# A first projection from a transposed input with split first blocks, new orders in attention, and a last store in two halves

## The diff under test

Four things change. (1) The host passes x transposed, and the first gain transposed. They are loaded first; VectorE scales tile 0 and GpSimd tile 1, in halves of four blocks of 128, and each half is split without any transpose on TensorE. The plain x is loaded later, for the sums of squares and the residual. Blocks 0 and 1 of layer 0 are rounded and split in halves, and block 0 is also loaded in halves. (2) TensorE starts with eight matmuls on the masks, whose results are not used, and then multiplies blocks 0, 1 and 2 of layer 0 for both tiles in turn; the order through the rest of layer 0's attention is new. (3) In both layers some `project` steps stand ahead of low parts on VectorE, and a few steps of TensorE's order in layer 1 move. (4) The last update of x and the store of tile 1 are made in two halves.

```diff
+            def load_first(half):
+
+                m, k, nk, col, n = BLOCKS[0]
+                k = half * nk // 2
+                sp.dma_start(raw[:, 0, half * BLOCK // 2:(half + 1) * BLOCK // 2].rearrange("p (k n) -> p k n", n=n),
+                             weights[m][0, k * P:(k + nk // 2) * P, col:col + n].rearrange("(k p) n -> p k n", p=P)
+                             ).then_inc(raw_in[0] if half else first_half_in, 16)
+
+            sp.dma_start(xT[0], xT_in[0]).then_inc(xT_in_done[0], 16)
+            sp.dma_start(gT[:], gT_in).then_inc(gT_in_done, 16)
+            load_first(0)
+            sp.dma_start(xT[1], xT_in[1]).then_inc(xT_in_done[1], 16)
+            load_first(1)
             load_block(0, 1, wait=False)
             load_block(0, 2, wait=False)
             load_bias(0, 0)
+            sp.dma_start(x[:, 0, :], x_in[0, 0:P, :]).then_inc(x_in_done[0], 16)
             sp.dma_start(x[:, 1, :], x_in[0, P:SEQ, :]).then_inc(x_in_done[1], 16)
             load_block(0, 3)
...
-            for t in range(T):
-                sp.wait_ge(x_ready, X_READY.done(depth - 1, (1, t)))
-                sp.dma_start(out[0, tokens(t), :], x[:, t, :]).then_inc(out_done, 16)
-            sp.wait_ge(out_done, 16 * T)
+            sp.wait_ge(x_ready, X_READY.done(depth - 1, (1, 0)))
+            sp.dma_start(out[0, tokens(0), :], x[:, 0, :]).then_inc(out_done, 16)
+            for c in range(2):
+                sp.wait_ge(half_ready, c + 1)
+                cols = slice(c * BANK, (c + 1) * BANK)
+                sp.dma_start(out[0, tokens(1), cols], x[:, 1, cols]).then_inc(out_done, 16)
+            sp.wait_ge(out_done, 16 * 3)
...
+            def scale_first(t):
+
+                for half in range(2):
+                    k = slice(4 * half, 4 * half + 4)
+                    nc.gpsimd.tensor_tensor(xT[t][:, k, :], xT[t][:, k, :],
+                                            gT[:, k].unsqueeze(2).broadcast_to([P, 4, P]), ALU.mult
+                                            ).then_inc(xT_scaled[t], 1)
...
             pool.wait_ge(const_ready, 8)
+            pool.wait_ge(gT_in_done, 16)
+            pool.wait_ge(xT_in_done[1], 16)
+            scale_first(1)
             rms_x(0, 0, 0)
+            rms_x(0, 0, 1)
             pool.wait_ge(tables_in, 32)
-            rms_x(0, 0, 1)
...
+            def hi_early(b, half):
+
+                if (b, half) == (0, 0):
+                    act.wait_ge(first_half_in, 16)
+                elif (b, half) in ((0, 1), (1, 0)):
+                    act.wait_ge(raw_in[b], 16)
+                part = slice(half * BLOCK // 2, (half + 1) * BLOCK // 2)
+                nc.scalar.activation(w["h"][:, b, part], raw[:, b, part], ACT.Copy
+                                     ).then_inc(hi_ready if half else hi_half, 1)
+
+            def hiT_early(t, half):
+
+                act.wait_ge(xT_scaled[t], half + 1)
+                k = slice(4 * half, 4 * half + 4)
+                nc.scalar.activation(actT["h"][:, k, tokens(t)], xT[t][:, k, :], ACT.Copy).then_inc(hiT_first[t], 1)
...
+            hiT_early(0, 0)
+            hiT_early(0, 1)
+            hi_early(0, 0)
+            hiT_early(1, 0)
+            hi_early(0, 1)
+            hiT_early(1, 1)
+            hi_early(1, 0)
+            hi_early(1, 1)
+            hi(0, 2, wait=False)
             act.wait_ge(x_in_done[0], 16)
             sum_x(0, 0, 0)
-            hiT(0, ("ht", 0, 0, 0))
-            hi(0, 0, wait=False)
-            hiT(0, ("ht", 0, 0, 1))
-            hi(0, 1, wait=False)
-            hi(0, 2, wait=False)
             act.wait_ge(x_in_done[1], 16)
             sum_x(0, 0, 1)
             hi(0, 3)
...
+            def lo_early(b, half):
+
+                dve.wait_ge(hi_ready if half else hi_half, b + 1)
+                part = slice(half * BLOCK // 2, (half + 1) * BLOCK // 2)
+                nc.vector.tensor_tensor(w["l"][:, b, part], raw[:, b, part], w["h"][:, b, part].bitcast(F32),
+                                        ALU.subtract).then_inc(lo_ready if half else lo_half, 1)
+
+            def scale_early(t):
+
+                dve.wait_ge(xT_in_done[t], 16)
+                dve.wait_ge(gT_in_done, 16)
+                for half in range(2):
+                    k = slice(4 * half, 4 * half + 4)
+                    nc.vector.tensor_tensor(xT[t][:, k, :], xT[t][:, k, :],
+                                            gT[:, k].unsqueeze(2).broadcast_to([P, 4, P]), ALU.mult
+                                            ).then_inc(xT_scaled[t], 1)
+
+            def loT_early(t, half):
+
+                k = slice(4 * half, 4 * half + 4)
+                dve.wait_ge(hiT_first[t], half + 1)
+                nc.vector.tensor_tensor(actT["l"][:, k, tokens(t)], xT[t][:, k, :],
+                                        actT["h"][:, k, tokens(t)].bitcast(F32), ALU.subtract
+                                        ).then_inc(loT_first[t], 1)
...
+            def finish_x():
+
+                name = ("down", 1, 1)
+                b = BANK_OF[name]
+                dve.wait_ge(drained[b], HELD[b].done(depth - 1, name) + 1)
+                dve.wait_ge(rstd_y_ready, R_Y.done(depth - 1, (1, 1)))
+                for c in range(2):
+                    cols = slice(c * BANK, (c + 1) * BANK)
+                    nc.vector.scalar_tensor_tensor(x[:, 1, cols], y[1][:, c, :], rstd_y[:, 1:2], x[:, 1, cols],
+                                                   ALU.mult, ALU.add).then_inc(half_ready, 1)
...
-            dve.wait_ge(x_in_done[0], 16)
-            scale_rows(0, 0, 0)
-            loT(0, ("ht", 0, 0, 0))
-            lo(0, 0)
-            loT(0, ("ht", 0, 0, 1))
-            lo(0, 1)
+            scale_early(0)
+            loT_early(0, 0)
+            loT_early(0, 1)
+            lo_early(0, 0)
+            loT_early(1, 0)
+            lo_early(0, 1)
+            loT_early(1, 1)
+            lo_early(1, 0)
+            lo_early(1, 1)
             lo(0, 2)
-            dve.wait_ge(x_in_done[1], 16)
-            scale_rows(0, 0, 1)
             for L in range(depth):
-                project(L, 0, 0)
-                lo(L, 3)
-                project(L, 1, 0)
-                loT(L, ("ht", 0, 1, 0))
-                loT(L, ("ht", 0, 1, 1))
-                project(L, 0, 1)
-                after(L, 0)
-                after(L, 1)
-                maxima(L, SWA, 0)
-                project(L, 1, 1)
-                after(L, 2)
-                keep_probsT(L, SWA, 0)
+                if L == 0:
+                    project(L, 0, 0)
+                    project(L, 0, 1)
+                    lo(L, 3)
+                    project(L, 1, 0)
+                    project(L, 1, 1)
+                    after(L, 0)
+                    after(L, 1)
+                    maxima(L, SWA, 0)
+                    project(L, 2, 0)
+                    after(L, 2)
+                    keep_probsT(L, SWA, 0)
+                else:
+                    project(L, 0, 0)
+                    lo(L, 3)
+                    project(L, 1, 0)
+                    loT(L, ("ht", 0, 1, 0))
+                    loT(L, ("ht", 0, 1, 1))
+                    project(L, 0, 1)
+                    after(L, 0)
+                    project(L, 1, 1)
+                    maxima(L, SWA, 0)
+                    after(L, 1)
+                    after(L, 2)
+                    keep_probsT(L, SWA, 0)
+                    project(L, 2, 0)
                 after(L, 3)
-                project(L, 2, 0)
                 normalise(L, SWA, 0)
...
                 keep_probsT(L, SWA, 2)
+                project(L, 3, 1)
                 after(L, 5)
-                project(L, 3, 1)
                 after(L, 6)
...
+            def first_block(t, half):
+
+                name = ("proj", 0, t)
+                nk, n = BLOCKS[0][2], BLOCKS[0][4]
+                if half == 0:
+                    claim(0, name)
+                right = {s: w[s][:, 0, :].rearrange("p (k n) -> p k n", k=nk) for s in "hl"}
+                for s, r in (("h", "h"), ("l", "h"), ("h", "l")):
+                    pe.wait_ge((loT_first if s == "l" else hiT_first)[t], half + 1)
+                    if r == "l":
+                        pe.wait_ge(lo_ready if half else lo_half, 1)
+                    else:
+                        pe.wait_ge(hi_ready if half else hi_half, 1)
+                    for k in range(half * nk // 2, (half + 1) * nk // 2):
+                        last = k == nk - 1 and r == "l"
+                        ins = nc.tensor.matmul(bank[BANK_OF[name]][:, 0:n], actT[s][:, k, tokens(t)], right[r][:, k, :],
+                                               start=k == 0 and (s, r) == ("h", "h"), stop=last)
+                if last:
+                    ins.then_inc(full[BANK_OF[name]], 1)
+
+            def warm(n):
+
+                for _ in range(n):
+                    nc.tensor.matmul(bank[5][:], masks[:, 1, :], masks[:].rearrange("p a n -> p (a n)"),
```

(59 more changed lines are left out.)

## The computation

```python
def hybrid_layer(x, ...):
    h = rms_norm(x, g_attn_pre)
    proj = jnp.einsum('bsd,de->bse', h, w_in) + b_in          # 1024 -> 2304
    mq, mk, mv, sq, sk, sv = jnp.split(proj, SPLIT_OFFSETS, axis=-1)
    # rotary positions on mq, mk, sq, sk
    mo = rms_norm(moba_attention(mq, mk, mv).reshape(b, s, MOBA_WIDTH), g_moba_out)
    so = rms_norm(swa_sink_attention(sq, sk, sv, sinks).reshape(b, s, SWA_WIDTH), g_swa_out)
    mix = jnp.concatenate([mo, so], axis=-1)
    x = x + rms_norm(jnp.einsum('bse,ed->bsd', mix, w_out), g_attn_post)
    h = rms_norm(x, g_ffn_pre)
    f = jax.nn.silu(jnp.einsum('bsd,df->bsf', h, w_gate)) * jnp.einsum('bsd,df->bsf', h, w_up)
    return x + rms_norm(jnp.einsum('bsf,fd->bsd', f, w_down), g_ffn_post)

def reference(x, w_in, ...):
    for i in range(2):
        x = hybrid_layer(x, ...)
    return x
```

## Baseline

| | |
|---|---|
| Median of 3 runs | 614.69 us (611.95 to 614.82) |
| The profiled execution's own time | 615.06 us |
| Its span in the trace | 613.3 us |
| TensorE busy (PE) | 587.2 us, 96% |
| VectorE busy (DVE) | 346.7 us, 57% |
| ScalarE busy (ACT) | 284.1 us, 46% |
| GpSimd busy (POOL) | 116.9 us, 19% |
| Mean granted TensorE clock | 0.992 of full speed |

### One profiled run, no edit

The page is one execution under the profiler, slowest core; times in us unless marked ns, Lnnn a source line. Parts: engine busy times, 40 slices in busy tenths (PEclk is TensorE's granted clock), DMA queues, the critical chain, the costliest instruction groups (busy, mean ns, idle before and its releaser), DMA issues.

```text
span 613.3 us, 7640 instructions
## 1 busy us (share of the span) xinstructions
PE 587.2 (96%) x3004; PEld 490.9 (80%) x3004; DVE 346.7 (57%) x404; ACT 284.1 (46%) x392; POOL 116.9 (19%) x164
## 2 busy tenths in 40 slices
PE   1998999999999999999999899999999999999995
PEld 1987887888888889888888687888888888898884
DVE  3667666676445445354585657749555555442632
ACT  4364445555443453244365555546654444423520
POOL 1539530340000000000153864016000000000000
PEclk9998999999999999999999899999999999999999
DMA  9954334085755561538465723236486556333701
GB/s 309 330 194 158 104 119 151 24 272 197 248 185 169 197 204 70 206 132 319 159 211 195 246 86 138 69 104 206 148 297 207 162 181 207 137 145 130 274 1 68
DMA packets 50628, 106.74 MB, mean 174 GB/s; under 512 B 2720, under 2 KB 9120, under 8 KB 50592
## 3 DMA queue, kind: packets, MB, share of 16 engines
q1 hardware_dynamic: 50592, 106.25, 50.9%
HBM read 105.19 MB, written 1.05 MB: 173 GB/s over the span
## 4 chain that ended last, share of the span: by engine, by line
PE 83%; POOL 5%; DVE 5%; ACT 3%; issue 1%; DMA 1%; POOLq 0%; SPq 0%; ACTq 0%; DVEq 0%
PE bank L999 74%; PE bank L1013 5%; PE bank L1063 2%; POOL work L422 2%; ACT w_h L500 2%; DVE w_l L703 2%; PE bank L1038 1%; POOL work L426 1%; DVE bank L766 1%; DMA gain_a<-in_g_attn_pre 1%; ACT work L549 1%; POOL work L425 1%; POOL work L424 1%; POOL work L423 0%; POOL work L427 0%
## 5 line engine op out<-in xcount | busy, mean ns | idle before, releaser
L703 DVE TENSOR_TENSOR w_l<-raw,w_h 128x2048 fp32r<-128x2048 f32 x92 | 210.5, 2292 | 151.0 <-ACT w_h L500 151.0
L999 PE MATMUL bank<-w_h,actT_h 128*128 128x512 f32 (+1 forms) x624 | 242.2, 388 | 4.8 <-DVE actT_l L715 4.6
L500 ACT ACTIVATE w_h<-raw 128x2048 fp32r<-128x2048 f32 x92 | 176.2, 1917 | 141.0 <-PE bank L999 122.4
L999 PE MATMUL bank<-w_h,actT_l 128*128 128x512 f32 (+1 forms) x624 | 235.4, 377 | 0.0
L999 PE MATMUL bank<-w_l,actT_h 128*128 128x512 f32 (+1 forms) x624 | 234.8, 376 | 0.0
L999 PEld LDWEIGHTS bank<-w_h,actT_h 128*128 128x128 f32 x624 | 119.2, 191 | 27.6 <-issue 7.7
L999 PEld LDWEIGHTS bank<-w_h,actT_l 128*128 128x128 f32 x624 | 119.1, 191 | 21.7
L999 PEld LDWEIGHTS bank<-w_l,actT_h 128*128 128x128 f32 x624 | 119.4, 191 | 18.7
L441 POOL TENSOR_TENSOR norms<-norms,constants 128x1 f32<-128x1 f32 x8 | 6.7, 838 | 346.7 <-ACT work L527 346.7
L1013 PE MATMUL bank<-ident,work 128*128 128x128 f32 x332 | 49.6, 279 | 14.5 <-DVE work L727 7.9
L1013 PEld LDWEIGHTS bank<-ident,work 128*128 128x128 f32 x332 | 40.3, 143 | 23.4 <-issue 7.9
(11 more groups left out here) (62 smaller groups left out, 375.3 us busy)
## 6 DMA issues: line engine op xcount, KB each, us to landing
raw<-in_w_gate SPq DMA_DIRECT2D x22, 1024.0 KB, 5.2
raw<-in_w_up SPq DMA_DIRECT2D x22, 1024.0 KB, 5.1
raw<-in_w_down SPq DMA_DIRECT2D x22, 1024.0 KB, 5.1
raw<-in_w_in SPq DMA_DIRECT2D x18, 1024.0 KB, 6.9
raw<-in_w_out SPq DMA_DIRECT2D x8, 1024.0 KB, 5.1
bias<-in_b_in SPq DMA_DIRECT2D x8, 256.0 KB, 5.8
x<-in_x SPq DMA_DIRECT2D x2, 512.0 KB, 6.5
gain_a<-in_g_attn_pre SPq DMA_DIRECT2D x2, 512.0 KB, 5.9
```

The lines of the kernel that those rows point to most:

```text
L500: nc.scalar.activation(w["h"][:, slot(b), :], raw[:, r, :], ACT.Copy).then_inc(hi_ready, 1)
L703: nc.vector.tensor_tensor(w["l"][:, slot(b), :], raw[:, slot(b, RAW), :], w["h"][:, slot(b), :].bitcast(F32), ALU.subtract).then_inc(lo_re ...
L999: ins = nc.tensor.matmul(bank[BANK_OF[name]][:, 0:n], left[s][:, at + k, tokens(t)], right[r][:, k, c * BANK:c * BANK + n], start=first an ...
```

## Expected

The prediction took TensorE to bound the kernel, busy 587.2 of 613.3 us. Its terms, 6.9 - 0.5 + 1.0 + 1.7 + 0.5, summed to 9.6 us gained; it forecast 605.0 us, between 601.5 and 609.5.

## Measured

| | before | after |
|---|---|---|
| Median | 613.92 us (611.95 to 614.82, 4 runs) | 621.63 us (620.2 to 622.66, 4 runs) |
| Span of the profiled execution | 613.3 us | 619.9 us |
| Mean granted TensorE clock | 0.992 | 0.981 |
| TensorE's waits for a rotation on GpSimd | 5.8 us | 12.0 us |

A forecast was written before the change was run, and what follows sets the result against it.

The forecast's parts named there:

- TensorE's first real matmul comes 6.9 us earlier: Opening of the kernel: with gain broadcast and transposes off the serial chain, real matmuls start from about 7.6 us, 6.9 us earlier.
- 0.5 us of waits in the first blocks, 1.0 us for the transposes that go: First projections: 0.5 us allowed for operands arriving late; the second tile's transposes leave TensorE's stream, 0.98 us gained.
- 1.7 us gained in the attention, as the rotations start earlier: Layer 0's attention, plus layer 1's reordering: both tiles projected sooner, so GpSimd's rotation starts earlier; 1.7 us credited.
- The clock: Layer 0's attention, 40 to 60 us: clock falls to 0.83 for ten of them, worth about 1.5 us.
- 0.5 us at the end: End of the kernel: update and store halved; the last half store starts no earlier but carries less, 0.5 us gained.
- The way to the other side: Rotation and softmax chains: the 6.9 us return as waits, with low-clock stretches in each layer; about 618 us, slower 0.02.

## Review

### Why the prediction was wrong

The kernel was forecast at 605.0 us and took 621.63, against 613.92 before. **The main cause is VectorE's new order.** A projection (which lets GpSimd start a rotation) that stands ahead of low parts of the weights either keeps a low part waiting for which TensorE waits, or sends two low parts in a row beside its rotation, which slows it. With three placements on VectorE moved and all else of the change kept, the kernel took 611.13 us, 10.5 us less: in layer 0 a query projection behind two low parts and another ahead of a copy, in layer 1 the old order. With layer 1's new order on VectorE made in both layers of the kernel before, and nothing else, it took 619.5 us in place of 613.31.

- **"TensorE's first real matmul comes 6.9 us earlier": the mechanism held, the size was off.** It came at 9.15 us, 5.4 us earlier. The sum had no term for the landing of the half weight block, for which ScalarE waited 1.59 us, to 7.95 us; that is the 1.5 us missing.
- **"0.5 us of waits in the first blocks, 1.0 us for the transposes that go": held.** By 30.4 us the change was 7.0 us ahead at equal work, where the forecast sum for this part was 7.4.
- **"1.7 us gained in the attention, as the rotations start earlier": this is the step that failed, in its sign.** The 7.0 us lead at 30.4 us was a lag of 4.0 us at 88.4 us, so 11.0 us were lost between, and 3.2 us more in layer 1's attention. One wait of 1.96 us for a rotation in layer 0 did go, as hoped, but larger ones came. The step looked at when a projection's operands are ready and not at the two things that really released a rotation: the free buffer, and VectorE's place in its list. The first query rotation started at 30.78 us, where the kernel before started it at 26.61, because the transpose that frees its buffer had been put behind block 3. VectorE then stood at a query projection until 37.24 us, waiting for GpSimd to read the buffer it writes, and block 4's low part stood behind it: 1.73 and 4.47 us of waits on TensorE. With the two low parts ahead of that projection the kernel took 618.49 us.
- **The last query projection of layer 0** stood behind a copy that waits for TensorE, and just ahead of two low parts; in the kernel before one of the two stood ahead of it. Its rotation started at 74.42 us, only 0.4 us ahead of the kernel before where TensorE was 1.4 us ahead, and two of its steps ran beside low parts and took 2.7 us each where one had (0.7 us is the free length). The two together, 1.0 and 2.0 us, are why TensorE waited 3.55 us in place of 0.61. With that one projection moved ahead of the copy the wait was 0.76 us and the kernel took 615.89 us. That removed the late start, and not the meeting with the low parts.
- **Layer 1** has no new start, and its lag grew in the trace from 3.9 us (324.08 against 320.15) to 7.1 us (387.63 against 380.48). With VectorE's order there as before, the kernel took 617.98 us, and with TensorE's put back too 618.63. At its longest wait, 3.45 us in place of 1.96, the rotation took 10.1 us in place of 8.2 (342.90 to 353.03 against 338.73 to 346.95 us), with three steps beside low parts in place of two. It started 4.2 us later than before, but TensorE came to its wait 4.6 us later, so the longer rotation accounts for the whole of it.
- **The clock** was counted among the gains of the attention (1.5 us were said to lie there) and became a loss. After the 3.55 us wait it was granted at 0.50 (1.2 of 2.4 GHz) for over 5 us, and the work up to the next transpose took 5.67 us in place of 3.26. So this wait cost 2.9 us by itself and 2.4 us afterwards. With only layer 1's orders put back, the same wait was followed by 4.85 us, 1.6 us too many, so what comes after differs from profile to profile.
- **"0.5 us at the end": held.** From the last matmul's start to the end of the span the kernel before needed 6.6 us (606.71 to 613.3) and the change 6.05 (613.85 to 619.9).

The way to the other side was named, with 618 us and a chance of 0.02: the lead turned into waits for rotations, with more time at half clock. That is what happened, though 3.6 us worse, and not through x and the norms arriving late: the waits at 35 and 40 us were released by a transpose, a rotation and a low part.

That the longer rotations are what lengthened layer 1's waits is read from the traces; no kernel kept VectorE's new order there and took away the meeting with low parts alone. TensorE's later transpose of the first keys in layer 0 was not undone alone; the 3.35 us wait that stayed in the kernel of 611.13 us stands there.

### What to carry to other kernels

Before a step is moved forward in an engine's fixed list, look up what it waits for itself (above all the buffer that it writes) and what then stands behind it: a projection moved ahead of a low part kept the low part waiting, and TensorE with it. Look too at what will run beside the chain that the step starts: here a second low part beside a rotation made it some 2 us longer. Where two engines share a chain with a third, list when each link is released, and not only when its data is ready. Price a wait on TensorE of 2 to 3.5 us at more than its length: the half clock behind a wait of 3.55 us cost 1.6 to 2.4 us more here.

### What the runs showed of the hardware

- A GpSimd multiply of 128x256 took 0.70 us alone and 2.4 to 2.8 us when it ran beside a low part on VectorE (128x2048, 2.29 us alone). A step of 128x64, 0.32 us alone, took 2.41 us (at 23.99 us in the changed kernel), so it is not slowed by a factor but held until the low part is done (it ends at 26.40 us, the low part at 26.22). The low parts were slowed too: two took 5.03 us in place of 4.58. The Trainium skill, "SBUF — State Buffer", section "Who interferes with whom", says that a VectorE instruction with two SBUF inputs contends with a GpSimd instruction that reads SBUF, and that the port pair which the two engines share is an exclusive lock. The traces agree: the low part is such an instruction, and a stretched 128x256 step ends some 0.6 us after it (79.86 against 79.28 us).
- The clock's answer to a wait was not the same each time. After 1.95 us of idle TensorE in layer 1 it stayed at 1.00 in one kernel's profile and fell to 0.50 in another's, where the work around was the same; after both 1.96 us waits of the kernel before it fell to 0.50. After 3.5 us it was 0.50 in the changed kernel at both places, while with VectorE's moves alone in the kernel before it was 0.84 over the first 1.1 us after a wait of 3.45 us in layer 0, and 0.50 only then.
- The granted clock read 1.00 in the opening of the kernel before, while 256-column matmuls started 0.21 us apart (15.07, 15.28, 15.50 us); at 29 us they started 0.12 us apart. So the recorded clock did not show the slow opening, and the spacing of the matmuls did. Eight matmuls on the masks ahead of the real ones did not avoid it: in the change the first groups of four started 0.86 to 0.99 us apart from 9.15 us on, and from 12.90 us they started 0.48 apart.
